# Warm-up products at the start, and the place of one query tile among the memory-key tiles, in an encoder-layer kernel

## What was changed

At the start the 17 products of zeros and their memset go, nine transposes of the identity are put ahead of the three input turns, and the 24 transposes behind them go. In the memory stage the tile `T_MQ_B` moves from between the second and third key tile to behind the fourth, on all engines; its load, and that of the last key tile, are issued ahead of two transfers (`z` row 9 and `kpad`) that they followed before or stood further from. The waits on `cleared` are renumbered.

```diff
-T_MK = (T_MQ + 1, T_MQ + 2, T_MQ + 4, T_MQ + 5)
-T_MQ_B = T_MQ + 3
+T_MK = T_MQ + 1
+T_MQ_B = T_MQ + 5
...
@@ SyncE
-        cols(T_MQ_B // 2, T_MQ_B % 2, w_in, C_MQ + 3 * P)
+        mem_tile(2)
         sp.dma_start(cos[:, :], I["c_cos"]).then_inc(q.att_consts, 16)
...
         sp.dma_start(z[:, 0:6, 6 * P:TT], gates[A_KEEP:A_KEEP + 6, :, 6 * P:TT].rearrange("r p c -> p r c")).then_inc(q.z_back, 16)
+        mem_tile(3)
+        cols(T_MQ_B // 2, T_MQ_B % 2, w_in, C_MQ + 3 * P)
         sp.dma_start(z[:, 9, :], gates[A_KEEP + 9]).then_inc(q.z_back, 16)
         sp.dma_start(kpad[:, P:P + TT], gates[A_KEEP + 8]).then_inc(q.z_back, 16)
-        mem_tile(2)
-        mem_tile(3)
...
@@ TensorE
-        pe.wait_ge(q.cleared, 1)
-        for _ in range(17):
-            pe.matmul(bank(0)[:, 0:P], z_sum[0][:, 0, :], z_sum[0][:, 1, :], start=True, stop=True)
         pe.wait_ge(q.consts, 16)
+        for _ in range(9):
+            pe.transpose(bank(0)[:, 0:P], ident[:, :], ident[:, :])
         for t in range(3):
             x_turn(t)
-        for _ in range(24):
-            pe.transpose(bank(0)[:, 0:P], ident[:, :], ident[:, :])
...
-        for i in range(2):
-            mem_tile(T_MK[i] // 2, T_MK[i] % 2, 0, i)
+        for i in range(4):
+            mem_tile((T_MK + i) // 2, (T_MK + i) % 2, 0, i)
         tile_start(T_MQ_B // 2, T_MQ_B % 2)
         for gi in range(3):
             proj_slice(PS_MQ_B + gi, (PS_MQ_B + gi) % 2, T_MQ_B % 2, gi)
-        for i in range(2, 4):
-            mem_tile(T_MK[i] // 2, T_MK[i] % 2, 0, i)
...
@@ ScalarE
-        split_hi(T_MK[1] // 2, 0)
-        split_hi(T_MQ_B // 2, 1, used=(q.mem_used, 1))
-        proj_out(PS_MQ_B, PS_MQ_B % 2, 7, 0)
-        split_hi(T_MK[2] // 2, 0, used=(q.mem_used, 2))
-        proj_out(PS_MQ_B + 1, (PS_MQ_B + 1) % 2, 7, 1)
-        split_hi(T_MK[3] // 2, 1, used=(q.proj_done, PS_MQ_B + 3))
-        proj_out(PS_MQ_B + 2, PS_MQ_B % 2, 7, 2)
-        split_hi(T_MV // 2, 0, used=(q.mem_used, 3))
+        split_hi((T_MK + 1) // 2, 0)
+        split_hi((T_MK + 2) // 2, 1, used=(q.mem_used, 1))
+        split_hi((T_MK + 3) // 2, 0, used=(q.mem_used, 2))
+        split_hi(T_MQ_B // 2, 1, used=(q.mem_used, 3))
         for t in range(2):
             act.wait_ge(q.proj_done, PS_MK + t + 1)
             act.activation(mk_rows[:, t, :], bank(6 + t), ACT.Copy).then_inc(q.proj_free, 1)
+        split_hi(T_MV // 2, 0)
+        for gi in range(3):
+            proj_out(PS_MQ_B + gi, (PS_MQ_B + gi) % 2, 7, gi)
         split_hi(T_MV // 2, 1)
...
@@ VectorE
-        dve.memset(z_sum[0][:, 0:2, :], 0.0).then_inc(q.cleared, 1)
...
-        split_lo(T_MK[1] // 2, 0)
-        split_lo(T_MQ_B // 2, 1)
+        split_lo((T_MK + 1) // 2, 0)
+        split_lo((T_MK + 2) // 2, 1)
         dve.wait_ge(q.att_consts, 32)
         rope_sin(1, rot[1], 16 * 17, P)
+        split_lo((T_MK + 3) // 2, 0)
         rope_cos(rot[0], P)
+        split_lo(T_MQ_B // 2, 1)
         rope_sum(1, rot[0], rot[1], 1)
         rope_sin(0, k_rot[1], 16 * 6, 2 * ROPE_DIM)
         rope_cos(k_rot[0], 2 * ROPE_DIM)
-        split_lo(T_MK[2] // 2, 0)
         rope_sum(0, k_rot[0], k_rot[1], 2)
-        split_lo(T_MK[3] // 2, 1)
         split_lo(T_MV // 2, 0)
```

More of the change, by code:

```diff
@@ L475, in program @@
     BRANCHES = (2, 0, 1)
-    PS_Z, PS_G, PS_GA, PS_FILL, PS_MQ, PS_MQ_B, PS_MK, PS_MV, PS_GATE_B, PS_END = 6, 9, 11, 15, 57, 60, 63, 65, 67, 91
+    PS_Z, PS_G, PS_GA, PS_FILL, PS_MQ, PS_MK, PS_MQ_B, PS_MV, PS_GATE_B, PS_END = 6, 9, 11, 15, 57, 60, 62, 65, 67, 91
     q = Semaphores(sem)
@@ L743, in mem_tile @@
         def mem_tile(n_):
-            h, k2, tile = n_ // 4, n_ % 4, (T_MV + n_ - 4 if n_ >= 4 else T_MK[n_])
+            h, k2, tile = n_ // 4, n_ % 4, (T_MV + n_ - 4 if n_ >= 4 else T_MK + n_)
             load(tile // 2, tile % 2, [(flat(tile % 2, s, 512), w_kv[:, 2 * k2 + s, 512 * h:512 * h + 512]) for s in range(2)])
@@ L906, in _ @@
             if TILES[p] >= NT - 1:
-                sp.wait_ge(q.cleared, 3)
+                sp.wait_ge(q.cleared, 2)
             if p == 8:
@@ L2318, in _ @@
         act.wait_ge(q.x1_acc_done, 9)
-        act.wait_ge(q.cleared, 3)
+        act.wait_ge(q.cleared, 2)
         x_split(1, 1)
@@ L3035, in _ @@
             a_low(1, 1, j)
-        dve.wait_ge(q.cleared, 4)
+        dve.wait_ge(q.cleared, 3)
         def window(c, par, last=False):
```

## The program it belongs to

```python
z = x @ w["w_in"]                      # one projection for all branches
gq, gk, gv, gr, ga, sq, sk, sv, mq, gl = jnp.split(z, SPLIT_AT, axis=-1)
o_a = gla(...)                         # branch A, linear attention
q, k = partial_rope(sq, pos), partial_rope(sk, pos)
o_b = swa_banded(q, k, v, sinks)       # branch B, sliding window
mk, mv = jnp.split(mem_prompt @ w_mem_kv, 2, axis=-1)
o_c = mem_attention(mq, mk, mv)        # branch C, 256 memory tokens
mix = (g_a * y_a + g_b * y_b + g_c * y_c) @ w["w_o"]
x = layer_norm(ALPHA * x + mix); x = layer_norm(ALPHA * x + conv_ffn(x))
```

## Where the time went without the edit

| what | us |
|---|---|
| time, median of 3 | 1751.48 (1747.55 to 1752.75) |
| profiled execution: its time / its span | 1747.55 / 1745.4 |
| TensorE busy | 1722.2 (99%) |
| VectorE / ScalarE / GpSimd busy | 1088.5 / 757.8 / 219.0 |
| first projection product starts | 13.25 |
| memory stage: first turn of memory rows to first attention score | 519.25 to 551.95 |
| TensorE's wait ahead of the turn of the memory keys (L1444) | 0.94 |

### Its profile

One profiled execution on the slowest core, in us unless ns is written; L12 is line 12 of the kernel. 1 busy time (PEld: TensorE's weight loads), 2 busy tenths in 40 slices (PEclk: granted clock), 3 DMA queues, 4 the chain that ended last, 5 costly groups with the idle time before them and its releaser, 6 DMA issues.

```text
span 1745.4 us, 31878 instructions
## 1 busy us (share of the span) xinstructions
PE 1722.2 (99%) x12185; PEld 1667.6 (96%) x12185; DVE 1088.5 (62%) x1556; ACT 757.8 (43%) x1366; POOL 219.0 (13%) x319
## 2 busy tenths in 40 slices
PE   9999999999999999999999999999999999999997
PEld 8999999999998899899998889999999999999997
DVE  6644432666645766566664788777777777554474
ACT  6433332445434555563340255444455444433342
POOL 0000000000001200000000033333333331002011
PEclk9999999999999999999999999999999999999999
DMA  5333328422436311125463232222222213875672
GB/s 165 111 109 109 122 77 256 117 71 76 138 93 206 105 46 49 52 90 147 141 203 96 80 85 85 86 73 73 73 73 74 87 58 130 269 250 171 210 234 72
DMA packets 191505, 207.84 MB, mean 119 GB/s; under 512 B 21525, under 2 KB 152406, under 8 KB 191414
## 3 DMA queue, kind: packets, MB, share of 16 engines
q1 hardware_dynamic: 189558, 200.60, 36.9%
q0 software_dynamic: 1856, 5.99, 1.0%
HBM read 157.43 MB, written 48.53 MB: 118 GB/s over the span
## 4 chain that ended last, share of the span: by engine, by line
PE 65%; DVE 3%; issue 1%; SPq 1%; DMA 1%; ACT 1%; POOL 0%; ACTq 0%; POOLq 0%; DVEq 0%
PE banks L1681 24%; PE banks L1179 10%; PE banks L1180 10%; PE banks L1181 10%; PE banks L1638 5%; PE banks L1475 1%; PE banks L1492 1%; PE banks L1487 1%; PE banks L1455 1%; PE banks L1460 1%; DMA kpad<-gates_scratch 1%; PE banks L1649 0%; DVE wo L2809 0%; PE banks L1615 0%; SPq L797 0%
## 5 line engine op out<-in xcount | busy, mean ns | idle before, releaser
L1681 PE MATMUL banks<-x_free_r,a_hi 128*128 128x256 f32 x1232 | 226.8, 282 | 0.8 <-DVE a_lo L2919 0.5
L1179 PE MATMUL banks<-act_hi,w_hi 128*128 128x352 f32 (+1 forms) x672 | 223.7, 333 | 2.3 <-DVE w_lo L2448 1.4
L1181 PE MATMUL banks<-act_hi,w_lo 128*128 128x352 f32 (+1 forms) x672 | 218.0, 324 | 0.0
L1180 PE MATMUL banks<-act_lo,w_hi 128*128 128x352 f32 (+1 forms) x672 | 217.9, 324 | 0.0
L1681 PEld LDWEIGHTS banks<-x_free_r,a_hi 128*128 128x128 f32 x1232 | 190.1, 188 | 1.3 <-DVE x_free_r L2945 0.7
L1681 PE MATMUL banks<-xs_hi,a_hi 128*128 128x274 f32 x616 | 178.8, 290 | 1.7 <-DVE xs_lo L2945 1.1
L1681 PE MATMUL banks<-xs_lo,a_hi 128*128 128x274 f32 x616 | 178.4, 290 | 0.0
L1681 PE MATMUL banks<-xs_hi,a_lo 128*128 128x274 f32 x616 | 178.3, 289 | 0.0
L1681 PE MATMUL banks<-x_free_r,a_lo 128*128 128x256 f32 x616 | 173.4, 281 | 0.0
L1180 PE MATMUL banks<-h_lo,w_hi 128*128 128x384 f32 (+1 forms) x448 | 147.3, 329 | 0.0
L1179 PE MATMUL banks<-h_hi,w_hi 128*128 128x384 f32 (+1 forms) x448 | 146.8, 328 | 0.0
(11 more groups left out here) (355 smaller groups left out, 4324.0 us busy)
## 6 DMA issues: line engine op xcount, KB each, us to landing
w_raw<-in_w_down SPq DMA_DIRECT2D x112, 256.0 KB, 3.5
w_raw<-in_w_in SPq DMA_DIRECT2D x80, 256.0 KB, 3.9
gate_in<-gates_scratch SPq DMA_DIRECT2D x24, 529.0 KB, 3.6
h_keep<-conv SPq DMA_DIRECT2D x22, 530.0 KB, 2.7
gates_scratch<-zu SPq DMA_DIRECT2D x11, 1058.0 KB, 7.1
w_raw<-in_w_up SPq DMA_DIRECT2D x44, 256.0 KB, 3.9
x_free<-in_w_up SPq DMA_DIRECT2D x44, 256.0 KB, 3.7
h_raw<-h_keep SPq DMA_DIRECT2D x22, 384.0 KB, 5.2
```

The costliest lines, as they stand in the source:

```text
L1179: pe.matmul(out, hi, b_hi, start=start, stop=False)
L1180: pe.matmul(out, hi, b_lo, start=False, stop=False)
L1181: return pe.matmul(out, lo, b_hi, start=False, stop=stop)
L1681: last = pe.matmul(out, a[j][:, k, :], x[s][j][:, k, :], start=fresh and k == 0 and n_ == 0, stop=k == 3 and n_ == 2, skip_group_check=True)
```

## Forecast, written ahead of the run

The prediction took TensorE, busy 99% of the span, to bound the kernel. It summed +1 us at the start and +2 us in the memory stage to +3 us, 1754.5 us, between 1750 and 1759.5.

## Timing with the edit

The edit cost 0.69% of the run time.

| | before | after |
|---|---|---|
| time, median (lowest to highest) | 1749.72 (1747.55 to 1752.75) | 1762.07 (1761.08 to 1762.87) |
| ratio, 95% interval | | 1.0069 (1.005 to 1.0088) |
| profiled execution: its time / its span | 1747.55 / 1745.4 | 1763.0 / 1760.9 |
| TensorE busy | 1722.2 (99%) | 1726.4 (98%) |
| first projection: its first product / its second slice | 13.25 / 20.95 | 13.40 / 23.95 |

The kernel became slower by 12.35 us in the medians. The profiled executions lie 15.5 us apart, because the one of before is at the low end of its runs and the one after above all runs of its timed set; the places are read from them, the sizes from the medians. The table gives the places: 3.0 us are lost by the second slice, 1.5 us more by the first key tile (4.47 us late), and from the first key tile to the second score 37.28 us stand against 26.85, which is 10.4 us.

What follows compares the result with a forecast made beforehand.

Steps and rivals of the forecast that it cites:

- The wait for the last key tile: Memory stage: TensorE waits about 1 us for the last key tile, counted within the stage's +2 us.
- the late value weights: Memory stage: loads of the value weights, at 548.11 before, come 2 to 3 us later, behind the rotated rows.
- The delay of the rotated rows: Memory stage: the rotated rows, released at 540.14 before, were expected 2 to 3 us later.
- the key transfer: Memory stage: issued some 5 us later behind the two moved loads, but with less traffic beside it; its end released the rotated rows.
- two residues of 1.2 us: Memory stage, VectorE: two weight residues, 2.4 us together, now stand between the three steps of the first rotation.
- half rate at the start: Start, first products: if they begin at half rate for about 3 us, they lose about 1.5 us.
- the chain of residues: Start, VectorE: the residues that release the first product may begin about 0.6 us earlier, no longer behind the zero products.
- a net of 1 us: Start: the earlier chain of residues against first products at half rate, put together at +1 us.
- the wait for the key rows: Memory stage: the 0.94 us wait for the key rows goes.
- some of the loss is given back: First attention steps: some waits there absorb part of the memory stage's delay, leaving +2 us.
- the way to the slower side: Both delays reach the end in full: start +3 us, memory stage 4 us, 1758.5 us, 0.4% slower; chance of slower 0.25.

## Afterwards

### Why the prediction was wrong

The prediction was +3 us, 1754.5 us, in a range from 1750 to 1759.5 us. The change made the kernel slower by 12.35 us (1762.07 against 1749.72), above that range. The main cause is the memory stage, where TensorE waits twice. Moved behind all four key tiles, the query tile, 11.7 us of TensorE's work, no longer covers the load of the last key tile (3.66 us of waiting), and its own third slice waits for an eviction that stands behind a late load on ScalarE (4.72 us). The granted clock falls behind both. With the memory-stage part of the change alone the kernel took 1760.93 us against 1749.22, 11.7 us more; with the new start alone it took 1750.36 us, 1.1 us more, not told from zero.

- **The wait for the last key tile was put at 1 us; it is 3.66 us.** The prediction gave no time for the load behind it. TensorE had two key tiles, 5.9 us, between the load's issue (536.14) and the place where it needed the tile (542.03). Splitting the tile into its rounded part and its residue takes 2.4 us of that, so a wait of 1 us would have needed the load to land in about 4.5 us; a value tile's load later in the stage took 3.76 us. But this load is issued behind 870 KB of z, with the second rotation table (529 KB) still on its way, and 7.2 us pass from issue to split (543.32). In the kernel before such a load took 9.8 us (531.67 to 541.50), longer still, and nobody waited, since the query tile ran meanwhile. With the z transfer moved behind that load, the time from issue to split fell by about 2 us (7.9 us in the mean of three kernels, 6.0 us of two), and the wait, 3.66 to 5.13 us in the three, was 2.35 and 2.75 us in the two. The Trainium skill, "DMA: Bandwidth & Descriptors", section "Queues, rings and completion order", says that on each DMA engine descriptors are consumed in ring order; the 2 us that came back agree.
- **That the moved query tile itself would wait was missing.** The prediction put the late value weights on the attention alone. In the new order on ScalarE the split of the first value tile stands ahead of the query tile's evictions, and TensorE's third slice writes the PSUM bank that the first slice's eviction frees: 4.72 us. With the split put behind the evictions that wait was gone from the profile, and the kernel took 1758.46 us in place of 1760.93, a gain that the times alone do not tell from zero. Part of the wait had moved, as 1.98 us, to the second score.
- **The delay of the rotated rows was put at 2 to 3 us; it is 4.6 us** (their stores begin at 549.19 in place of 540.14, less the 4.47 us by which the stage was late). The prediction looked at the key transfer (`kpad`) and at two residues of 1.2 us between the steps of the rotation. The key transfer came out as forecast: issued 5.6 us later than before (the lateness of the stage taken off) and landing in 7.5 us in place of 10.1 us, it alone would have held the stores back by 3.0 us. The other 1.6 us come from the late key tile: VectorE stands idle 4.68 us ahead of its residue, and the rotation stands behind it. So the late load is not all of the second wait: where z was moved behind the load and the tile came earlier, the key transfer released the stores and the second wait was 5.34 us.
- **The clock in the memory stage was missing.** The prediction priced half rate at the start alone. Behind the two waits the clock fell from 1.00 to a mean of 0.66 and 0.72, and the products there took 1.4 and 1.6 us longer than at 2.4 GHz. So 8.4 us of waiting cost 11.4 us.
- **At the start the mechanism was right, the size uncertain.** As forecast, the first products began at half rate once the 24 fillers were gone. In the profile of the kernel after half rate lasted about 6 us where 3 us were forecast (granted clock 0.54 over the first 6.75 us), and the first product came at 13.40 against 13.25, though the chain of residues ahead of it began 0.47 us earlier (0.6 forecast); 3.0 us were lost by the second slice, against a net of 1 us forecast. With the new start alone the same loss was 0.9 us in the profile and 1.1 us in the median: the forecast's size, but not told from zero, and the two profiles show that it could have come out otherwise. With the 24 fillers put back into that start the kernel took 1749.15 us, as before, and its first products ran at full pace; the 17 products of zeros bring nothing that can be measured. The Trainium skill, "TensorE: Matmul & The Clock Gate", section "Part 1: The HAM clock gate (the "warmup" mystery)", says that the default state is the throttled one, which activity releases, and that the slow start varies from run to run; both losses, 3.0 and 0.9 us for the same start, agree.
- **What was right:** the wait for the key rows (0.94 us) is gone, and some of the loss is given back behind the first score, 1.1 us by the second. And the way to the slower side was named, by delays that reach the end in full, but with 4 us for the memory stage where the runs show 11.7.

The first key tile of the kernel after is 4.47 us late in its profile, of which the start explains 3.0 us; the other 1.5 us is a stretch at half clock in branch A's last step, which other executions, of kernels with either start, show or do not show. It is no part of the change's cost that the runs could tell. What would be left of the loss if both waits of the memory stage were gone was not tried: with z behind the load and the evictions ahead of the split, the kernel still took 5.4 us more than before, with 2.75 and 1.98 us of waiting.

### What to carry to other kernels

A long piece of work between short tiles is cover for their loads: before it is moved, list what loads land under it and how long each takes in that traffic, not on a quiet queue. Read each engine's new order as a queue: here a split that waited for a load held every eviction behind it on ScalarE, and through the PSUM bank TensorE's products. When one late load is eased, look which transfer then comes last; here it was the key transfer, issued behind it, and much of the gain went into the second wait. A wait on TensorE can cost more than its length: here 8.4 us of waiting cost 11.4 us, as the clock fell behind it. Fillers right ahead of the first long work kept its pace in the profiles; those ahead of the input turns brought nothing measurable.

### What the runs showed of the hardware that was not expected

The clock fell without any idle time in the trace. In the kernel after TensorE was busy throughout from 512 to 519.61, first with branch A's small products (32 tokens), and the granted clock went from 1.00 to 0.69 and 0.50 at 514 to 517; the same products in the kernel before kept 1.00. The stretch took about 1.5 us longer than in the kernel before.

Behind a wait of 1.98 us, with small products and transposes ahead of it, the clock fell to 0.50. In the kernel before the waits of the same place, 0.94 and 0.39 us, left it at 1.00.

In the first microseconds the instructions ran at a slower pace than the granted clock tells, which reads 1.00 there: the 24 transposes of the input turns took 4.86 us in the kernel after and 2.78 us in the kernel before. The 34 passes of the zero products took between 5.41 and 6.76 us in five executions with the same start.
